# Adding the per-layer gate's bias on VectorE in place of one-row products on TensorE

## The chip, the cores and the metric

The kernel runs on all eight cores of one Trainium2 chip. Each core computes one of the eight batch elements (2048 rows of 1024 channels) with the same program; the cores exchange nothing. The metric is the device time in microseconds of the slowest core.

## What is computed

One decoder layer, cut here to what matters for the change. After the mixers and the FFN, a per-layer gate is put on the row, and a last norm follows:

```
gate_p = jax.nn.sigmoid(rms_norm(x, g_ple_gate[i]) @ w_ple_gate[i] + b_ple_gate[i])
e = rms_norm(p[i] @ w_ple[i], g_ple[i])
x = x + gate_p * e
...
return rms_norm(x, g_final)
```

The bias `b_ple_gate` has 1024 values, one for each output channel. The result has rows on the partitions and channels along the free dimension, so the bias differs along the free dimension and is the same on every partition.

## The kernel before, in words

The 2048 rows are worked in four blocks of 512 (`NB` = 4), each of four tiles of 128 rows. A function `order()` writes one list of steps by hand; each engine walks the same list and issues its own part of each step, in that order. So the list sets the order on every engine's queue, and semaphores say when an instruction may start. Steps of the next block's mixers are slipped in beside the present block's steps through the table `BESIDE`.

A block goes through: the merge of the two mixers (`mg`, eight steps), the output projection (`wo`), the FFN (`ffh`, `ffm`, then down in `dnm` and `dnt`), and the gate stage that the change touches. In the gate stage, for each tile `i` of 128 rows:

- `nt`: TensorE transposes the normed tile (L865), ScalarE copies it to `h2` (L1092).
- `pg`: TensorE multiplies tile `i` with the gate's weights, in two halves of 512 columns, eight products each (L1078), and ends each half with a ninth product that adds the bias: a row of ones times `bpg_sb`, which holds the bias in two of its rows (L1081). The result takes two PSUM banks: 4 and 5 for tiles 0 and 2, 6 and 7 for tiles 1 and 3. ScalarE then takes tanh in place, in PSUM (L1246).
- `px`: VectorE computes (tanh + 1) times the embedding out of PSUM (L1606), which frees the two banks, and adds half of it to the residual row `x_res` (L1610).
- `fq`: ScalarE squares the row and sums it (L1258), GpSimd makes the root (L762, L764).
- `pf`: VectorE multiplies with the root and the final gain (L1620). `po` sends the row out.

The last tile of the last block is worked in two halves of 512 columns (L1243, L1598, L1600, L1254, L1615), since nothing follows it.

TensorE may start `pg` of tile 2 only when `px` of tile 0 has freed banks 4 and 5, and `pg` of tile 3 only when `px` of tile 1 has freed 6 and 7. After the stage, `mg` of the next block uses bank 4 for its first product group `ga`, bank 5 for `pa`, banks 0 and 1 for the first `gb` and `pb`; its second step uses 4, 5, 6, 7. So `ga` of step 0 waits for `px` of tile 2, and `pa` of step 1 waits until VectorE has evicted `pa` of step 0 (L1557), an instruction that stands on VectorE behind the gate stage's last ones (`px` 3 and `pf` 2). TensorE's dense products of the other steps are on L858, of the FFN's down projection on L1040 and L1050.

The order of the gate stage's steps is this part of `order()`:

```
for kind, i in (("nt", 1), ("pg", 0), ("ns", 3), ("nt", 2), ("px", 0), ("pg", 1), ("nt", 3), ("fq", 0), ("px", 1), ("pf", 0), ("pg", 2),
                ("fq", 1), ("px", 2), ("pf", 1), ("pg", 3), ("fq", 2), ("px", 3), ("pf", 2)):
```

Here `ns` is the scaling of a row by its root on VectorE (L1576), ahead of its transpose. Beside the four gate stages stand: in the first, `xq`, `xs` and `xt` of later tiles (the transposed input copied to `hm`, L1092) and four product groups `ua` on `hm`; in the second, one `xt` and four `ua`; in the third and the last, nothing.

## Time and profile before

| | |
|---|---|
| median of 3 runs | 1106.66 us (1103.04, 1106.66, 1107.26) |
| the profiled execution | 1102.95 us; span of its slowest core 1101.4 us |
| spans of the eight cores | 1096.7 to 1101.4 us |
| TensorE | 991.8 us busy, 90% of the span |
| VectorE | 653.2 us, 59% |
| ScalarE | 524.8 us, 48% |
| GpSimd | 145.4 us, 13% |
| mean granted TensorE clock | 0.964 (1 is 2.4 GHz) on the core shown |

The page and the trace are those of core 5, the slowest. A time in a row is counted from the start of its span. A matmul's row lasts longer than the time by which the next one may follow it, since they are pipelined; a row with "x8" runs from the start of the first to the end of the last. What stands in brackets behind a row is how long the engine had been idle and whose work ended that.

### The profile page before, as it was taken

To read this page: it belongs to the slowest core of one execution; us is meant where nothing else is said; L and a number is where in the kernel's file an instruction comes from. 1 tells how busy PE (TensorE), PEld (TensorE's weight loads), DVE (VectorE), ACT (ScalarE), POOL (GpSimd) and SP (SyncE) were. 2 spreads that over 40 slices of the span, in tenths; PEclk is the share of its full clock that TensorE was granted. 3 is DMA by queue.
4 is the path that set the end of the run, shared out by engine and by line. 5 is a ranking of instruction groups with operands and counts; after the bars stand their busy time and mean duration, and the time that the engine had idled before them with its cause. 6 is when DMAs were issued, how large, how long until landed. Compare 5 with 4: busy or idle time off the path is not lost.

```text
span 1101.4 us, 18751 instructions; the slowest of 8 cores (1096.7 to 1101.4 us)
## 1 busy us (share of the span) xinstructions
PE 991.8 (90%) x6016; PEld 483.9 (44%) x6016; DVE 653.2 (59%) x988; ACT 524.8 (48%) x754; POOL 145.4 (13%) x278
## 2 busy tenths in 40 slices
PE   1737959998998989999999999999999999999995
PEld 1224424553443444456444444464444444644442
DVE  4798876526785674856685556647865563411145
ACT  3465664336656463246676552256773432311124
POOL 5110322211111220020011110010000110100011
PEclk9866969999999999999999999999999999999998
DMA  9999899999997629759985649745444477455431
GB/s 203 217 186 169 131 135 241 250 194 226 192 178 230 200 101 285 224 121 235 230 236 154 201 133 276 262 118 189 137 132 146 152 228 249 134 193 154 115 106 77
DMA packets 75839, 202.07 MB, mean 183 GB/s; under 512 B 24416, under 2 KB 26592, under 8 KB 75744
## 3 DMA queue, kind: packets, MB, share of 16 engines
q1 hardware_dynamic: 63216, 159.21, 45.2%
q0 software_dynamic: 11952, 40.80, 25.0%
q8 instruction: 52, 0.85, 0.3%
q10 hardware_dynamic: 576, 0.85, 0.3%
q14 instruction: 43, 0.35, 0.1%
HBM read 203.62 MB, written 43.78 MB: 225 GB/s over the span
## 4 chain that ended last, share of the span: by engine, by line
PE 71%; DVE 10%; issue 8%; ACT 7%; DMA 2%; POOL 1%; DVEq 0%; SPq 0%; ACTq 0%; POOLq 0%
PE ps L858 40%; PE ps L1040 7%; PE ps L1050 5%; PE ps L1013 5%; PE ps L1078 4%; PE ps L1025 4%; PE ps L865 2%; DMA x_res<-x 2%; DVE lcx L1444 2%; PE ps L1062 1%; PE ps L970 1%; ACT hm L1092 1%; PE ps L965 1%; ACT L1092 1%; PE ps L890 1%
## 5 line engine op out<-in xcount | busy, mean ns | idle before, releaser
L858 PE MATMUL ps<-h,slot 128*128 128x512 bf16 x1216 | 269.0, 379 | 0.1
L858 PE MATMUL ps<-hm,slot 128*128 128x512 bf16 x896 | 224.6, 402 | 13.9 <-ACT hm L1092 4.6
L858 PEld LDWEIGHTS ps<-h,slot 128*128 128x128 bf16 x1216 | 118.4, 98 | 142.4 <-issue 1.7
L858 PEld LDWEIGHTS ps<-hm,slot 128*128 128x128 bf16 x896 | 90.1, 102 | 130.6 <-issue 38.6
L1580 DVE TENSOR_TENSOR hid<-ftmp,ps 128x512 bf16<-128x512 f32 x88 | 59.0, 683 | 131.3 <-ACT ftmp L1092 68.7
L1092 ACT ACTIVATE hid<-ps,hcol 128x512 f32<-128x512 f32 x58 | 39.7, 687 | 101.9 <-PE ps L858 101.8
L1040 PE MATMUL ps<-slot,hid 128*128 128x512 bf16 x384 | 87.5, 384 | 0.0
L1092 ACT ACTIVATE ftmp<-ps 128x512 f32<-128x512 f32 x88 | 51.2, 596 | 63.7 <-PE ps L858 55.7
L1444 DVE SCALAR_TENSOR_TENSOR lcx<-a2r,colp_sb,lcx 128x512 f32<-128x512 bf16 (+1 forms) x96 | 74.5, 776 | 10.3
L762 POOL TENSOR_SCALAR rcol<-stat 128x1 f32<-128x1 f32 x79 | 21.9, 277 | 382.1 <-ACT hid L1220 138.5
L1050 PE MATMUL ps<-slot,hid 128*128 128x512 bf16 x320 | 72.3, 379 | 0.0
L757 POOL DMA_DIRECT2D slot<-wall x64 | 35.6, 559 | 270.8 <-PE ps L858 200.4
L1092 ACT ACTIVATE hm<-ps,hcol 128x512 f32<-128x512 f32 x48 | 31.5, 685 | 75.5 <-PE ps L890 44.7
L1557 DVE SCALAR_TENSOR_TENSOR hid<-hid,ps 128x512 f32<-128x512 f32 x48 | 32.6, 684 | 57.0 <-PE ps L858 56.8
L1078 PE MATMUL ps<-slot,h 128*128 128x512 bf16 x256 | 60.5, 379 | 1.5 <-DVE ftmp L1606 1.1
L858 PE MATMUL ps<-A,slot 128*128 128x512 bf16 x256 | 59.5, 379 | 0.0
L1013 PE MATMUL ps<-slot,hid 128*128 128x512 bf16 x256 | 57.5, 379 | 0.9 <-DVE hid L1551 0.5
L1040 PEld LDWEIGHTS ps<-slot,hid 128*128 128x128 bf16 x384 | 37.6, 99 | 45.4 <-issue 2.3
L1220 ACT ACTIVATE hid<-x_res 128x1024 bf16<-128x1024 f32 x32 | 33.7, 1054 | 43.4 <-DVE x_res L1564 25.9
L1585 DVE TENSOR_TENSOR x_res<-x_res,ps 128x512 f32<-128x512 f32 x32 | 21.9, 685 | 48.2 <-PE ps L1050 48.2
L1576 DVE SCALAR_TENSOR_TENSOR xnf<-x_res,rcol,gB 128x1024 bf16<-128x1024 f32 x32 | 41.0, 1281 | 15.5 <-POOL rcol L764 15.5
L858 PE MATMUL ps<-w,slot 128*128 128x512 bf16 x192 | 47.0, 379 | 1.0 <-ACT w L1092 1.0
(204 smaller groups left out, 1371.8 us busy)
## 6 DMA issues: line engine op xcount, KB each, us to landing
slot<-w_bf SPq DMA_DIRECT2D x185, 512.0 KB, 5.1
slot<-wall POOLq DMA_DIRECT2D x63, 512.0 KB, 14.7
w_bf<-slot SPq DMA_DIRECT2D x52, 512.0 KB, 10.8
x_res<-x SPq DMA_DIRECT2D x16, 512.0 KB, 10.7
out<-x_res SPq DMA_DIRECT2D x15, 512.0 KB, 7.3
w_bf<-wall POOLq DMA_DIRECT2D x11, 512.0 KB, 20.2
stmp<-x SPq DMA_DIRECT2D x10, 512.0 KB, 6.0
gB<-gains SPq DMA_DIRECT2D x8, 512.0 KB, 10.1
```

The costliest lines, as they stand in the source:

```text
L757: e.dma_start(out=slots[slot_at[n]][:, 0:size], in_=src[:, 0:size]).then_inc(dcast[slot_at[n]], 16)
L858: mm = e.matmul(bank, lhsT=w[:, c0 + k * step:c0 + k * step + 128], rhs=rhs(k), start=(k == 0), stop=(k == kt - 1))
L1013: mm = e.matmul(bank[:, hf * 512:(hf + 1) * 512], lhsT=blk(hid, k)[:, i * 128:(i + 1) * 128], rhs=w[:, (k % 4) * 512:(k % 4 + 1) * 512], s ...
L1025: mm = e.matmul(bank[:, i * 256:(i + 1) * 256], lhsT=w[:, q * 1024 + k * 128:q * 1024 + (k + 1) * 128], rhs=blk(h2, k)[:, i * 256:(i + 1) ...
L1040: mm = e.matmul(bank, lhsT=blk(hid, k)[:, tt * 128:(tt + 1) * 128], rhs=w[:, (k % 4) * 512:(k % 4 + 1) * 512], start=(k == 0), stop=False)
L1050: mm = e.matmul(bank, lhsT=blk(hid, k)[:, j * 128:(j + 1) * 128], rhs=w[:, (k % 4) * 512:(k % 4 + 1) * 512], start=False, stop=(k == 21))
L1078: e.matmul(half, lhsT=blk(h2, k)[:, i * 128:(i + 1) * 128], rhs=w[:, (k % 4) * 512:(k % 4 + 1) * 512], start=(k == 0), stop=False)
L1092: e.activation(out=out, in_=in_, func=func, **kw).then_inc(drained_by(group), 1)
L1220: e.activation(out=gate_tmp(0).bitcast(BF16), in_=xr_tile(j), func=AF.Square, accum_out=stat[:, w:w + 1]).then_inc(nq_a, 1)
L1444: e.scalar_tensor_tensor(out=acc if k < 3 else xcb[i % 2], in0=ub[:, k:k + TB], scalar=col(C_CONVW + 8 * k + i), in1=acc, op0=ALU.mult, op ...
L1576: e.scalar_tensor_tensor(out=xnf[:, (j % 2) * D:(j % 2 + 1) * D], in0=xr_tile(j), scalar=rcol[:, w:w + 1], in1=gB[:], op0=ALU.mult, op1=AL ...
L1580: e.tensor_tensor(out=blk(hid, i), in0=F(i % 2), in1=bank_of(("fu", b, i)), op=ALU.mult).then_inc(drained_by(("fu", b, i)), 1)
```

## The change

The ninth product of each half goes (32 in all), and with it the row of ones. The bias is loaded as a tile with the same 1024 values on all 128 partitions. A new step `pb` stands ahead of each `px`: VectorE adds the bias tile to the PSUM banks in place (one instruction of 1024 columns, two of 512 for the last tile), and ScalarE's tanh moves from step `pg` to step `pb` and waits for that add. Beside it, the halved copy of the column parameters (`hcol`) goes; the columns that were used halved are halved in place by two instructions in the opening.

```diff
-        for kind, i in (("nt", 1), ("pg", 0), ("ns", 3), ("nt", 2), ("px", 0), ("pg", 1), ("nt", 3), ("fq", 0), ("px", 1), ("pf", 0), ("pg", 2),
-                        ("fq", 1), ("px", 2), ("pf", 1), ("pg", 3), ("fq", 2), ("px", 3), ("pf", 2)):
+        for kind, i in (("nt", 1), ("pg", 0), ("ns", 3), ("nt", 2), ("pb", 0), ("px", 0), ("pg", 1), ("nt", 3), ("fq", 0), ("pb", 1), ("px", 1), ("pf", 0), ("pg", 2),
+                        ("fq", 1), ("pb", 2), ("px", 2), ("pf", 1), ("pg", 3), ("fq", 2), ("pb", 3), ("px", 3), ("pf", 2)):
...
-                    e.dma_start(out=bpg[:], in_=bpg_d).then_inc(dbpg, 16)
+                    e.dma_start(out=bpg[:], in_=bpg_d.broadcast_to([128, D])).then_inc(dbpg, 16)
...
-                            e.matmul(half, lhsT=blk(h2, k)[:, i * 128:(i + 1) * 128], rhs=w[:, (k % 4) * 512:(k % 4 + 1) * 512], start=(k == 0), stop=False)
-                        if b == 0 and i == 0 and hf == 0:
-                            e.wait_ge(dbpg, 16)
-                        mm = e.matmul(half, lhsT=ones_row[:, hf * 128:(hf + 1) * 128], rhs=bpg[:], start=False, stop=True)
+                            mm = e.matmul(half, lhsT=blk(h2, k)[:, i * 128:(i + 1) * 128], rhs=w[:, (k % 4) * 512:(k % 4 + 1) * 512], start=(k == 0), stop=(k == 7))
...
-                elif kind == "pg":
-                    e.wait_ge(*fill_of(("pg", b, i)))
+                elif kind == "pb":
+                    e.wait_ge(bias_v, 4 * b + i + 1)
                     e.activation(out=bank_of(("pg", b, i)), in_=bank_of(("pg", b, i)), func=AF.Tanh, scale=0.5).then_inc(pg_a, 1)
...
-                    ts_(hcol[:], colp[:], 0.5)
+                    ts_(colp[:, C_BIN + 12:C_CONVW], colp[:, C_BIN + 12:C_CONVW], 0.5)
+                    ts_(colp[:, C_BR:C_LAM], colp[:, C_BR:C_LAM], 0.5)
...
+                elif kind == "pb":
+                    if b == 0 and i == 0:
+                        e.wait_ge(dbpg, 16)
+                    by_half = b == NB - 1 and i == 3
+                    for hf, name in enumerate(("pg", "pgh") if by_half else ("pg",)):
+                        bank = bank_of((name, b, i))
+                        e.wait_ge(*fill_of((name, b, i)))
+                        e.tensor_tensor(out=bank, in0=bank, in1=bpg[:, hf * 512:(hf + 1) * 512] if by_half else bpg[:], op=ALU.add).then_inc(bias_v, 1)
```

TensorE's order is otherwise the same, and so are GpSimd's and the DMA queue's.

VectorE in the gate stage of the third block, before. Semaphore `s_root_p` counts GpSimd's roots, `s_pg_a` ScalarE's tanhs; `s_drained` and `s_filled` belong to a PSUM bank. The first row is `ns` 3, then come `px` 0, `px` 1, `pf` 0, `px` 2, `pf` 1 and `px` 3:

```order
L1576 SCALAR_TENSOR_TENSOR xnf<-x_res,rcol,gB 128x1024 [waits s_filled3,s_root_p]
L1606 SCALAR_TENSOR_TENSOR ftmp<-ps,ftmp 128x1024 [waits s_drained1,s_pg_a]
L1610 SCALAR_TENSOR_TENSOR x_res<-ftmp,x_res 128x1024 [waits s_drained5,s_drained4,s_ns_v]
L1606 SCALAR_TENSOR_TENSOR ftmp<-ps,ftmp 128x1024 [waits s_drained3,s_pg_a]
L1610 SCALAR_TENSOR_TENSOR x_res<-ftmp,x_res 128x1024 [waits s_drained7,s_drained5,s_ns_v]
L1620 SCALAR_TENSOR_TENSOR x_res<-x_res,rcol,gD 128x1024 [waits s_root_p]
L1606 SCALAR_TENSOR_TENSOR hid<-ps,hid 128x1024 [waits s_drained1,s_pg_a]
L1610 SCALAR_TENSOR_TENSOR x_res<-hid,x_res 128x1024 [waits s_drained5,s_drained6,s_ns_v]
L1620 SCALAR_TENSOR_TENSOR x_res<-x_res,rcol,gD 128x1024 [waits s_root_p]
L1606 SCALAR_TENSOR_TENSOR hid<-ps,hid 128x1024 [waits s_drained3,s_pg_a]
```

The same place on VectorE after the change, up to `pf` 1:

```order
L1572 SCALAR_TENSOR_TENSOR xnf<-x_res,rcol,gB 128x1024 [waits s_filled3,s_root_p]
L1591 TENSOR_TENSOR ps<-ps,bpg_sb 128x1024 [waits s_filled5]
L1609 SCALAR_TENSOR_TENSOR ftmp<-ps,ftmp 128x1024 [waits s_drained1,s_pg_a]
L1613 SCALAR_TENSOR_TENSOR x_res<-ftmp,x_res 128x1024 [waits s_drained5,s_drained4,s_ns_v]
L1591 TENSOR_TENSOR ps<-ps,bpg_sb 128x1024 [waits s_filled7]
L1609 SCALAR_TENSOR_TENSOR ftmp<-ps,ftmp 128x1024 [waits s_drained3,s_pg_a]
L1613 SCALAR_TENSOR_TENSOR x_res<-ftmp,x_res 128x1024 [waits s_drained7,s_drained5,s_ns_v]
L1620 SCALAR_TENSOR_TENSOR x_res<-x_res,rcol,gD 128x1024 [waits s_root_p]
L1591 TENSOR_TENSOR ps<-ps,bpg_sb 128x1024 [waits s_filled5]
L1609 SCALAR_TENSOR_TENSOR hid<-ps,hid 128x1024 [waits s_drained1,s_pg_a]
L1613 SCALAR_TENSOR_TENSOR x_res<-hid,x_res 128x1024 [waits s_drained5,s_drained6,s_ns_v]
L1620 SCALAR_TENSOR_TENSOR x_res<-x_res,rcol,gD 128x1024 [waits s_root_p]
```

Each add stands directly ahead of the `px` that uses its tanh, and behind all of the tile before it, `pf` of the tile before that included.

ScalarE in the same stage, before. The L1092 rows copy the transposed tiles 1, 2 and 3 (`nt`), L1246 is tanh, L1258 the square of `fq`:

```order
L1092 ACTIVATE h2<-ps 128x8x128 [waits s_filled3]
L1246 ACTIVATE ps<-ps 128x1024 [waits s_filled5]
L1092 ACTIVATE h2<-ps 128x8x128 [waits s_filled2]
L1246 ACTIVATE ps<-ps 128x1024 [waits s_filled7]
L1092 ACTIVATE h2<-ps 128x8x128 [waits s_filled3]
L1258 ACTIVATE ftmp,stat<-x_res 128x1024 [waits s_px_v]
L1246 ACTIVATE ps<-ps 128x1024 [waits s_filled5]
L1258 ACTIVATE ftmp,stat<-x_res 128x1024 [waits s_px_v]
L1246 ACTIVATE ps<-ps 128x1024 [waits s_filled7]
L1258 ACTIVATE hid,stat<-x_res 128x1024 [waits s_px_v]
```

The same place on ScalarE after the change:

```order
L1088 ACTIVATE h2<-ps 128x8x128 [waits s_filled3]
L1088 ACTIVATE h2<-ps 128x8x128 [waits s_filled2]
L1242 ACTIVATE ps<-ps 128x1024 [waits s_bias_v]
L1088 ACTIVATE h2<-ps 128x8x128 [waits s_filled3]
L1254 ACTIVATE ftmp,stat<-x_res 128x1024 [waits s_px_v]
L1242 ACTIVATE ps<-ps 128x1024 [waits s_bias_v]
L1254 ACTIVATE ftmp,stat<-x_res 128x1024 [waits s_px_v]
L1242 ACTIVATE ps<-ps 128x1024 [waits s_bias_v]
L1254 ACTIVATE hid,stat<-x_res 128x1024 [waits s_px_v]
L1242 ACTIVATE ps<-ps 128x1024 [waits s_bias_v]
```

Each tanh has moved one or two instructions back, behind the square of the tile before it, and waits for VectorE's adds (`s_bias_v`) where it waited for TensorE.

## Rows read from the trace of the kernel before

**Rows 1.** The page, busy time, share of the span and instructions of each engine.

```profile
PE 991.8 (90%) x6016; PEld 483.9 (44%) x6016; DVE 653.2 (59%) x988; ACT 524.8 (48%) x754; POOL 145.4 (13%) x278
```

**Rows 2.** Groups of instructions by line: count, busy us, mean ns of one, idle before.

```profile
L1081 PE MATMUL ps<-bpg_sb,ones_row 128*128 128x512 bf16 x32 | 12.1, 379 | 0.0
L1585 DVE TENSOR_TENSOR x_res<-x_res,ps 128x512 f32<-128x512 f32 x32 | 21.9, 685 | 48.2 <-PE ps L1050 48.2
```

**Rows 3.** Stretches: length, busy PE, PEld, DVE, ACT, POOL, then granted clock, DMA.

```profile
658.00:868.00 210.00, 208.00 (x1167) 101.06 (x1166) 131.58 (x213) 104.69 (x149) 13.60 (x29) 1.00 0.58 181
...
888.00:1070.00 182.00, 180.30 (x912) 87.35 (x911) 57.99 (x72) 41.65 (x67) 9.48 (x25) 1.00 0.56 178
```

**Rows 4.** Timeline of TensorE, third gate stage: start us, us, instruction.

```profile
873.72 0.38 PE L1081 MATMUL ps<-bpg_sb,ones_row 128*128 128x512 bf16 x1
...
886.49 1.89 PE L858 MATMUL ps<-hm,slot 128*128 128x512 bf16 x8
...
894.26 1.03 PE L858 MATMUL ps<-w,slot 128*128 128x512 bf16 x4
```

**Rows 5.** Timeline of VectorE, third gate stage.

```profile
873.46 1.28 DVE L1576 SCALAR_TENSOR_TENSOR xnf<-x_res,rcol,gB 128x1024 bf16<-128x1024 f32 x1 [0.85 <-POOL rcol L764]
875.32 1.23 DVE L1606 SCALAR_TENSOR_TENSOR ftmp<-ps,ftmp 128x1024 f32<-128x1024 f32 x1 [0.57 <-ACT ps L1246]
...
884.39 1.22 DVE L1606 SCALAR_TENSOR_TENSOR hid<-ps,hid 128x1024 f32<-128x1024 f32 x1
885.85 1.23 DVE L1610 SCALAR_TENSOR_TENSOR x_res<-hid,x_res 128x1024 f32<-128x1024 f32 x1 [0.24 <-DVE hid L1606]
887.00 1.28 DVE L1620 SCALAR_TENSOR_TENSOR x_res<-x_res,rcol,gD 128x1024 f32<-128x1024 f32 x1
```

**Rows 6.** Timeline of ScalarE, third gate stage: tanh of tile 0.

```profile
874.20 1.01 ACT L1246 ACTIVATE ps<-ps 128x1024 f32<-128x1024 f32 x1 [0.92 <-PE ps L1081]
```

**Rows 7.** Timelines of the first gate stage: VectorE, TensorE, ScalarE, TensorE.

```profile
394.84 1.28 DVE L1576 SCALAR_TENSOR_TENSOR xnf<-x_res,rcol,gB 128x1024 bf16<-128x1024 f32 x1 [0.85 <-POOL rcol L764]
...
405.48 1.89 PE L1078 MATMUL ps<-slot,h 128*128 128x512 bf16 x8 [1.10 <-DVE ftmp L1606]
...
410.54 1.02 ACT L1092 ACTIVATE hm<-ps 128x1024 bf16<-128x1024 bf16 x1
...
411.81 8.36 PE L858 MATMUL ps<-hm,slot 128*128 128x512 bf16 x38 [1.84 <-ACT hm L1092]
```

**Rows 8.** Timelines around the second gate stage: ScalarE, then TensorE.

```profile
647.94 1.02 ACT L1092 ACTIVATE h<-ps 128x1024 bf16<-128x1024 bf16 x1
648.85 1.06 ACT L1258 ACTIVATE ftmp<-x_res 128x1024 bf16<-128x1024 f32 x1
...
657.04 1.89 PE L858 MATMUL ps<-hm,slot 128*128 128x512 bf16 x8
...
664.81 1.03 PE L858 MATMUL ps<-w,slot 128*128 128x512 bf16 x4
```

**Rows 9.** Timelines of the last gate stage: VectorE, ScalarE, VectorE.

```profile
1074.67 1.28 DVE L1576 SCALAR_TENSOR_TENSOR xnf<-x_res,rcol,gB 128x1024 bf16<-128x1024 f32 x1 [0.85 <-POOL rcol L764]
...
1086.03 0.59 ACT L1243 ACTIVATE ps<-ps 128x512 f32<-128x512 f32 x1
...
1089.40 0.68 DVE L1598 SCALAR_TENSOR_TENSOR hid<-ps,hid 128x512 f32<-128x512 f32 x1
```

**Rows 10.** TensorE after two idle times: timeline, then stretches (PE busy, clock, DMA).

```profile
274.47 3.27 PE L858 MATMUL ps<-hm,slot 128*128 128x512 bf16 x8 [3.06 <-DVE stmp L1489]
...
275.00:279.00 4.00, 4.00 (x15) 0.71 0.97 199
...
411.00:415.00 4.00, 3.19 (x15) 1.00 0.97 366
```

**Rows 11.** VectorE's timeline in the opening, and the bias's DMA (KB, us to landing).

```profile
14.45 2.48 DVE L1428 SCALAR_TENSOR_TENSOR lcx<-x_res,rcol,gA 128x1024 bf16<-128x1024 f32 x2 [2.99 <-DMA gA<-gains]
...
bpg_sb<-bpg POOLq DMA_DIRECT2D x1, 128.0 KB, 3.1
```

More of the change, by code:

```diff
@@ L389, in build_nc @@
     gains_d = din("gains", [5, D])
-    bpg_d = din("bpg", [128, 512])
+    bpg_d = din("bpg", [1, D])
     wrbd_d = din("wr_bd", [128, 8 * 128])
@@ L470, in build_nc @@
         colp = sb("colp_sb", [128, NCOL], F32)
-        hcol = sb("hcol", [128, NCOL], F32)
         dcol = sb("dcol", [128, 32], F32)
@@ L546, in build_nc @@
         ang, scr = s5_in[:].bitcast(F32)[:, 0:16 * NTAB], h2_f[:, 0:16 * NTAB]
-        SET_V = {"init": 11, "logm": 12, "theta": 17, "theta8": 22, "ang": 24, "lam": 26, "angle": 30, "mag": 32, "cos": 35, "pow": 38, "cprime": 61, "E": 69, "half": 75, "out": 81}
+        SET_V = {"init": 9, "logm": 10, "theta": 15, "theta8": 20, "ang": 22, "lam": 24, "angle": 28, "mag": 30, "cos": 33, "pow": 36, "cprime": 59, "E": 67, "half": 73, "out": 79}
         SET_P = {"E": 1, "CB": 2, "state": 3, "sel": 6}
@@ L597, in hc @@
         def hc(c):
-            return hcol[:, c:c + 1]
+            return colp[:, c:c + 1]
         def pair3(ap, h):
@@ L1306, in dve @@
                     zero(halo[:])
-                    zero(ones_row[:])
-                    for hf in range(2):
-                        e.wait_ge(set_v, done)
-                        zero(ones_row[32 * hf:32 * hf + 1, hf * 128:(hf + 1) * 128], 1.0)
                     zero(crt[:])
```

15 lines of the change are left out of this document (7 added, 8 removed).

## The prediction, made before the changed kernel ran

> **What bounds the kernel now.** I read the busy shares first, then the stretches between the gate stages, then the timelines of the four gate stages engine by engine. Over the whole span TensorE is the fullest engine, 90% against 59% for VectorE [rows 1]. The stretches behind the second and the third gate stage show it more sharply: TensorE is busy 208.0 of 210 us and 180.3 of 182, at the full clock of 2.4 GHz [rows 3]. So a delay of TensorE at the end of a gate stage has at most 2.0 and 1.7 us of idle time behind it to be made up in, and otherwise goes through to the end. That makes the change a question of four places, and the average share of VectorE says nothing on them. In a gate stage the reader should look at two things: when VectorE's product with the embedding (L1606) frees a pair of banks, and whether TensorE is already waiting. In the third stage TensorE doesn't wait: its rows carry no idle time in brackets [rows 4]. In the first it already does: tile 3 starts 1.10 us late, behind L1606, and the next products 1.84 us late, behind ScalarE's copy to `hm` [rows 7].
>
> **What goes.** 32 products [rows 2]. Eight products follow one another in 1.89 - 0.38 = 1.51 us for seven steps [rows 2, 7], 0.216 us a step. So 32 x 0.216 = 6.9 us of TensorE, 1.73 us in each stage, if TensorE is what each stage waits for.
>
> **What comes.** One add of 128x1024 in PSUM for each tile, between product and tanh. No row shows VectorE writing PSUM. Its nearest row is the 128x512 add out of PSUM, 685 ns [rows 2]; the 128x1024 operation with one PSUM input takes 1.22 us [rows 5], and I take that value, since it has the same width and source. Lower bound 1.01 us: ScalarE's in-place pass over the same banks [rows 6]. Upper bound 1.37 us: two of the 685 ns adds. A hand-over between engines costs 0.11 us: tanh ends at 875.21, L1606 starts at 875.32 [rows 5, 6]. So from the start of an add to the start of L1606 of the same tile 1.22 + 0.11 + 1.01 + 0.11 = 2.45 us. From L1606 to L1610 1.46 us; from L1610 to the next instruction 1.15, that is 0.08 less than its duration, and so 1.20 behind the gain's product L1620 (1.28) [rows 5].
>
> The order decides the rest. VectorE's queue has tile by tile: add, L1606, L1610, `pf` of the tile before. It stands still while ScalarE works on the tanh, since the next add is queued behind L1606. From the add of tile 0 to that of tile 1: 2.45 + 1.46 + 1.15 = 5.06 us. From tile 1 to 2 and 2 to 3 with `pf` between: 6.26 us. TensorE needs 16 x 0.216 = 3.46 us for a tile. VectorE with ScalarE becomes the bound of the stage.
>
> **Third stage** (nothing beside it). The first add follows the last row scaling: 873.46 + 1.20 = 874.66 [rows 5]. The sums are there by then: the last product starts 2 x 0.216 before 873.72, and TensorE to ScalarE took 0.48 us from that start [rows 4, 6], which gives 873.77. Adds at 874.66, 879.72, 885.98, 892.24. ScalarE's square of the tile before ends just as the second add does (881.0) and costs nothing. L1606 of tile 2 runs from 888.43 to 889.65, and `ga` of the next block can start at 889.76; it started at 886.49 [rows 4]: 3.27 us late. VectorE then has L1606 of tile 3 at 894.69, L1610 at 896.15, `pf` 2 at 897.30, and only at 898.50 the eviction of `pa` (0.69), which frees bank 5 at 899.30. `pa` of the second merge step started at 894.26 [rows 4]. TensorE, 36 products after 889.76, would be there at 897.5. So **5.04 us late**. From there on a merge step has 28 products, 6.0 us, for three VectorE instructions of 0.69: the backlog is gone.
>
> **Second stage** (24 `ua` products stand ahead of the third transpose). Four removed products put that transpose's copy at 647.94 - 0.86 = 647.08; square at 647.99, tanh of tile 1 at 649.05 [rows 8]. With the same steps: L1606 of tile 1 at 650.17, in time for tile 3; add 2 at 653.98, L1606 of tile 2 ends at 657.65, `ga` at 657.76 against 657.04; add 3 at 660.24, eviction of `pa` at 666.50, next `pa` at 667.30 against 664.81 [rows 8]: **2.49 us late**.
>
> **First stage.** Add 0 at 394.84 + 1.20 = 396.04 [rows 7]; another row scaling (1.28) stands between tiles 0 and 1, so add 1 at 402.30, tile 3 on TensorE at 406.08 against 405.48, add 2 at 408.56, its tanh at 409.89. The copy to `hm` now stands behind that tanh: 410.82 against 410.54 [rows 7]. `ua` is **0.28 us late**; ScalarE and VectorE catch up during the four `ua`.
>
> **Last stage.** Same order as the third, 1201.21 us later (1074.67 against 873.46) [rows 5, 9]. The add of the last tile's first half starts at 1093.45, ends at 1094.14, tanh of 0.59 us, L1598 at 1094.95 against 1089.40 [rows 9]. What follows is as before: **5.55 us late**.
>
> Sum: 0.28 + 2.49 + 5.04 + 5.55 = 13.4 us, with the 6.9 us of products already credited. The profiled execution's 1102.95 becomes 1116.3. That execution and one of the three runs lie at 1103, the other two at 1107; their middle is 1104.85, 1.8 under the median shown. I forecast from the middle: **1118.2 us**.
>
> **What costs nothing.** The second halving instruction of the opening and the removed memsets: VectorE stands 2.99 us idle for a DMA soon after [rows 11]. The wider bias DMA was 128 KB and landed in 3.1 us [rows 11]; twice that, issued a down projection ahead of the first add, would delay one add once if that cover were gone. If the opening's cover were gone, it would cost about one small instruction, 0.3 us.
>
> Bounds: 3 + 2 + 4 + 3.5 adds lie on the four chains. At 1.01 us each the sum falls by 2.6, at 1.37 it rises by 1.9. If the idle 2.0 and 1.7 us of the stretches take up delay, up to 3.7 come back.
>
> **The rivals.** (1) *TensorE stays the bound* and the change is faster: 24 x 0.216 = 5.2 us in three stages, and in the last 1.73 less an add of 0.69 and a hand-over, 0.9. 1104.85 - 6.1 = 1098.8. For it: 90% against 59%, and no TensorE wait in the third stage. Against it: it holds only while VectorE's step from tile to tile stays under TensorE's 3.9 us (16 products and a transpose), and by its queue it is 6.26. Chance 0.05. The Trainium skill, Perfetto Trace Analysis, section Identifying the Most-Contended Engine, has the engine of highest occupancy unloaded first, and by that rule alone this rival would be the forecast; the rows of the single stage speak against it.
>
> (2) *The backlog never reaches TensorE*, only the tail pays: -5.2 + 5.55, that is 1105.2, no change. It needs tile 2's banks freed by 886.5 - 1.7 = 884.8 in the third stage, where the steps give 889.65. Chance 0.07.
>
> (3) *The clock falls at the new gaps.* Behind 3.06 us idle eight products took 3.27 us in place of 1.89, and the granted clock read 0.71, a mix of 2.4 and 1.2 GHz; behind 1.84 us it stayed at 1.00 [rows 7, 10]. The largest new gap is 889.76 - 886.96 = 2.8 us, between the two. A fall costs 1.4 us; at `ga` of the third stage the wait of 1.8 us ahead of `pa` covers it, so one or two falls that count: 1119.6 to 1121.0. Chance 0.10. The Trainium skill, TensorE: Matmul & The Clock Gate, section on how oscillation bites in real kernels, says that an idle gap can bring the half clock back and that the price is paid anew at each. By that rule the sum would be 14.8 to 16.2.
>
> **How the numbers follow.** Forecast 0.78, rivals 0.05, 0.07, 0.10. Range 1111 to 1125: below 1103.0 + 13.4 - 2.6 - 2.8 (most of what can come back), above 1107.3 + 13.4 + 1.9 + 2.8. It leaves out rivals 1 and 2 and little else. About 0.5% (5.5 us) is what a measurement here tells from no change: faster 0.05, same 0.07, slower 0.88.
>
> **What would show it.** Adds of about 1.2 us; 6.3 us from add 2 to add 3 in the third and last stage; TensorE idle some 2.8 us ahead of `ga` and 1.8 ahead of the second `pa` of the fourth block, released by VectorE; the last half's L1598 5.5 us later against its stage's start. Wrong if TensorE goes through the three hand-overs without idle time, if the adds take well under 1 us, or if the lateness of a stage is gone before the next.

## The result, and the profile after

The changed kernel is slower: the ratio to the kernel before is 1.0135, 95% interval 1.0117 to 1.0152. On the kernel before's 1105 us that is 14.9 us (12.9 to 16.8). The profiled execution took 1118.24 us (span 1116.7, on core 0) against 1102.95. The median over all six executions of the changed kernel is 1159.83 us, because in three of them one die ran at a lower clock; the comparison leaves those out, and the other three took 1118.24, 1119.69 and 1121.75 us.

The page of the changed kernel, its line of busy times (answers to [rows 1]), and three lines of its groups:

```profile
PE 987.4 (88%) x5984; PEld 480.2 (43%) x5984; DVE 671.2 (60%) x1003; ACT 526.1 (47%) x754; POOL 146.2 (13%) x278
...
L857 PE MATMUL ps<-hm,slot 128*128 128x512 bf16 x896 | 224.4, 402 | 18.5 <-DVE hid L1607 4.9
```

```profile
L1077 PE MATMUL ps<-slot,h 128*128 128x512 bf16 x256 | 58.5, 379 | 7.3 <-DVE ftmp L1607 6.9 <-issue 0.2
...
L1591 DVE TENSOR_TENSOR ps<-ps,bpg_sb 128x1024 f32<-128x1024 f32 x15 | 18.4, 1225 | 0.0
...
L1591 DVE TENSOR_TENSOR ps<-ps,bpg_sb 128x512 f32<-128x512 f32 x2 | 1.3, 692 | 0.0
```

TensorE has 32 products less to do, and a lower busy share. The gate's products (L1077) now wait 7.3 us, 6.9 of them behind VectorE's product with the embedding (L1607, L1606 before). In VectorE's list of the changed kernel above, this product stands as L1609; its L1572, L1609, L1613 and L1620 are L1569, L1607, L1611 and L1621 in the trace. One add of 1024 columns inside PSUM takes 1.225 us, one of 512 columns 0.692. Both engines' shares of busy time moved by two points or less; nothing in them tells of 15 us.

Where the time went shows when the execution is cut at the first gate product of each stage. On each core's timeline of TensorE this gives five segments; the mean over the eight cores of the profiled execution, in us:

| segment | before | after | difference | predicted |
|---|---|---|---|---|
| start to first gate stage | 388.07 | 389.67 | 1.6, but see below | 0 |
| first to second | 242.00 | 243.12 | 1.12 | 0.28 |
| second to third | 236.78 | 239.21 | 2.43 | 2.49 |
| third to last | 201.21 | 206.22 | 5.01 | 5.04 |
| last to the end of the span | 30.59 | 36.25 | 5.66 | 5.55 |

The last three segments agree between cores within 0.2 us. The first one differs from core to core by up to 5.8 us in one and the same execution, so one execution says little about it.

The third stage, on core 0: VectorE's timeline (answers to [rows 5]):

```profile
878.08 1.28 DVE L1569 SCALAR_TENSOR_TENSOR xnf<-x_res,rcol,gB 128x1024 bf16<-128x1024 f32 x1 [0.85 <-POOL rcol L763]
879.28 1.23 DVE L1591 TENSOR_TENSOR ps<-ps,bpg_sb 128x1024 f32<-128x1024 f32 x1
881.72 1.22 DVE L1607 SCALAR_TENSOR_TENSOR ftmp<-ps,ftmp 128x1024 f32<-128x1024 f32 x1 [1.21 <-ACT ps L1242]
883.19 1.23 DVE L1611 SCALAR_TENSOR_TENSOR x_res<-ftmp,x_res 128x1024 f32<-128x1024 f32 x1 [0.25 <-DVE ftmp L1607]
884.33 1.23 DVE L1591 TENSOR_TENSOR ps<-ps,bpg_sb 128x1024 f32<-128x1024 f32 x1
...
890.57 1.23 DVE L1591 TENSOR_TENSOR ps<-ps,bpg_sb 128x1024 f32<-128x1024 f32 x1
893.00 1.22 DVE L1607 SCALAR_TENSOR_TENSOR hid<-ps,hid 128x1024 f32<-128x1024 f32 x1 [1.20 <-ACT ps L1242]
...
896.80 1.22 DVE L1591 TENSOR_TENSOR ps<-ps,bpg_sb 128x1024 f32<-128x1024 f32 x1
...
903.03 1.28 DVE L1550 SCALAR_TENSOR_TENSOR hid<-hid,ps 128x512 f32<-128x512 f32 x2
```

TensorE's timeline of the second stage (answers to [rows 8]), then of the third (answers to [rows 4]), both on core 0:

```profile
659.96 1.89 PE L857 MATMUL ps<-hm,slot 128*128 128x512 bf16 x8 [2.28 <-DVE hid L1607]
...
669.46 1.02 PE L857 MATMUL ps<-w,slot 128*128 128x512 bf16 x4 [1.57 <-DVE hid L1550]
...
883.09 3.61 PE L1077 MATMUL ps<-slot,h 128*128 128x512 bf16 x16 [0.45 <-DVE ftmp L1607]
888.13 3.61 PE L1077 MATMUL ps<-slot,h 128*128 128x512 bf16 x16 [1.43 <-DVE ftmp L1607]
894.37 3.45 PE L857 MATMUL ps<-hm,slot 128*128 128x512 bf16 x8 [2.62 <-DVE hid L1607]
...
903.86 1.02 PE L857 MATMUL ps<-w,slot 128*128 128x512 bf16 x4
```

The reader is to see the starts of the adds: 879.28, 884.33, 890.57, 896.80, so steps of 5.05, 6.24 and 6.23 us; inside each, 1.2 us in which VectorE waits for the tanh. TensorE needs 3.46 us of products and a transpose for a tile, so each pair of banks comes later than the last: it waits 0.45, then 1.43, then 2.62 us (`ga`, 894.37). After 2.62 us of idle time the eight products of `ga` took 3.45 us in place of 1.89: the clock had fallen to its lower level (the granted clock from 894 to 898 is 0.57, a mix of 2.4 and 1.2 GHz). That cost nothing here, since the eviction of `pa` (903.03) came late enough to cover it; in the second stage, where `ga` kept its clock on this core, the wait of 1.57 us ahead of `pa` stands open.

The other cores show that it cost nothing. In the second stage the clock fell at `ga` on six cores, behind 2.27 us (here core 1), and in the third on three, behind 2.62; the cores with a fall and those without have the same second-to-third segment (239.18 to 239.22 us) and, but for 0.2 us on core 6, the same third-to-last one (206.19 to 206.21).

```profile
655.37 3.27 PE L857 MATMUL ps<-hm,slot 128*128 128x512 bf16 x8 [2.27 <-DVE hid L1607]
```

The two long stretches behind the second and the third stage (answers to [rows 3]; length, busy PE, PEld, DVE, ACT, POOL, then granted clock):

```profile
660.00:872.00 212.00, 208.48 (x1161) 100.76 (x1161) 134.72 (x215) 105.33 (x149) 13.14 (x29) 1.00 0.58 178
906.00:1078.00 172.00, 170.30 (x859) 82.55 (x858) 49.95 (x64) 37.20 (x59) 7.46 (x20) 1.00 0.52 166
```

TensorE is as full as before behind the gate stages (3.5 and 1.7 us idle, of which 1.6 is the wait ahead of `pa` of the second stage). There is no room there to make a delay good.

The last stage, VectorE's timeline (answers to [rows 9]; the stage's first gate product was at 1080.42):

```profile
1085.48 1.22 DVE L1591 TENSOR_TENSOR ps<-ps,bpg_sb 128x1024 f32<-128x1024 f32 x1
...
1103.19 1.29 DVE L1591 TENSOR_TENSOR ps<-ps,bpg_sb 128x512 f32<-128x512 f32 x2
1104.67 0.69 DVE L1599 SCALAR_TENSOR_TENSOR hid<-ps,hid 128x512 f32<-128x512 f32 x1 [0.18 <-ACT ps L1239]
```

L1599 starts 24.25 us behind the stage's first product. Before it was 18.58 (1089.40 less 1070.82): 5.67 us later.

The first stage is where the prediction missed. TensorE's timeline there (answers to [rows 7]), first on core 0, then on core 1, and core 1's stretch with the granted clock (the number ahead of the last two):

```profile
408.08 3.61 PE L1077 MATMUL ps<-slot,h 128*128 128x512 bf16 x16 [2.63 <-DVE ftmp L1607]
...
414.02 8.79 PE L857 MATMUL ps<-hm,slot 128*128 128x512 bf16 x40 [1.88 <-ACT hm L1088]
```

```profile
402.29 5.30 PE L1077 MATMUL ps<-slot,h 128*128 128x512 bf16 x16 [2.63 <-DVE ftmp L1607]
...
409.41 8.79 PE L857 MATMUL ps<-hm,slot 128*128 128x512 bf16 x40 [1.37 <-ACT hm L1088]
```

```profile
402.00:406.00 4.00, 3.71 (x11) 1.47 (x12) 3.71 (x4) 1.15 (x2) 0.74 (x2) 0.64 0.00 0
```

Both cores wait the same 2.63 us ahead of tile 3. On core 1 the sixteen products then took 5.30 us, 1.69 more, at a granted clock of 0.64, a mix of 2.4 and 1.2 GHz; on core 0 they took 3.61. Six of the eight cores show the fall and have first-to-second segments of 243.3 to 243.5 us; cores 0 and 2 don't, and have 242.3 and 242.1.

### The profile page after: what moved, and what is told of

The parts are those of the page before. It is cut to its first block, busy times and chain, and to the rows that moved or that the text cites. A ratio compares the mean times of both kernels' runs of the same rounds, so it can differ in the third digit from the quotient of the medians.

```text
span 1116.7 us, 18718 instructions; the slowest of 8 cores (1112.1 to 1116.7 us)
## 1 busy us (share of the span) xinstructions
PE 987.4 (88%) x5984; PEld 480.2 (43%) x5984; DVE 671.2 (60%) x1003; ACT 526.1 (47%) x754; POOL 146.2 (13%) x278
## 4 chain that ended last, share of the span: by engine, by line
PE 65%; DVE 13%; issue 9%; ACT 8%; DMA 2%; POOL 1%; DVEq 1%; SPq 0%; ACTq 0%; POOLq 0%
PE ps L857 39%; PE ps L1039 7%; PE ps L1049 5%; PE ps L1012 5%; PE ps L1024 4%; DVE lcx L1437 2%; DMA x_res<-x 2%; PE ps L864 1%; PE ps L1061 1%; DVE ps L1591 1%; ACT ps L1242 1%; PE ps L969 1%; ACT hm L1088 1%; PE ps L889 1%; PE ps L964 1%
## 5 line engine op out<-in xcount | busy, mean ns | idle before, releaser
L1088 ACT ACTIVATE hid<-ps,colp_sb 128x512 f32<-128x512 f32 x58 | 39.6, 686 | 97.4 <-PE ps L857 97.4
L1088 ACT ACTIVATE hm<-ps,colp_sb 128x512 f32<-128x512 f32 x48 | 31.4, 684 | 77.7 <-PE ps L889 46.7
L1077 PE MATMUL ps<-slot,h 128*128 128x512 bf16 x256 | 58.5, 379 | 7.3 <-DVE ftmp L1607 6.9
L1569 DVE SCALAR_TENSOR_TENSOR xnf<-x_res,rcol,gB 128x1024 bf16<-128x1024 f32 x32 | 41.0, 1281 | 15.5 <-POOL rcol L763 15.5
```

What stands on the lines that cost most here:

```text
L1077: mm = e.matmul(half, lhsT=blk(h2, k)[:, i * 128:(i + 1) * 128], rhs=w[:, (k % 4) * 512:(k % 4 + 1) * 512], start=(k == 0), stop=(k == 7))
L1088: e.activation(out=out, in_=in_, func=func, **kw).then_inc(drained_by(group), 1)
L1569: e.scalar_tensor_tensor(out=xnf[:, (j % 2) * D:(j % 2 + 1) * D], in0=xr_tile(j), scalar=rcol[:, w:w + 1], in1=gB[:], op0=ALU.mult, op1=AL ...
```

## The experiments

The theory: VectorE's queue, with the tanh inside it, steps by 6.24 us a tile, and frees the banks and evicts `pa` too late. Rivals: TensorE's own work is the bound after all; the new place of the tanh in ScalarE's queue costs; the opening's edits cost; the banks, held through add, tanh and product, are what costs, not the queue. All kernels were cut at the same places. The table has the mean of each segment over the eight cores of the profiled execution, in us, and the ratio of the times; the letters are used below.

| kernel | first to second | second to third | third to last | last to end | ratio to before (95%) |
|---|---|---|---|---|---|
| before | 242.00 | 236.78 | 201.21 | 30.59 | 1 |
| after | 243.12 | 239.21 | 206.22 | 36.25 | 1.0135 (1.0117 to 1.0152) |
| A adds and products | 242.25 | 240.11 | 206.21 | 36.23 | 1.0147 (1.0128 to 1.0166) |
| B no add | 240.28 | 236.65 | 202.72 | 33.39 | 1.0022 (1.0007 to 1.0038) |
| C neither | 240.75 | 235.09 | 199.66 | 29.71 | 0.9958 (0.9937 to 0.9979) |
| D sums in SBUF | 244.91 | 239.55 | 207.90 | 36.34 | 1.0194 (1.0176 to 1.0211) |
| E half width | 240.84 | 238.16 | 204.78 | 34.93 | 1.0065 (1.0050 to 1.0080) |
| F no add, tanh early | 238.54 | 235.12 | 199.69 | 29.72 | 0.9942 (0.9926 to 0.9957) |
| G new order | 241.64 | 235.04 | 200.77 | 32.70 | 0.9995 (0.9983 to 1.0006) |
| H new order, sums in SBUF | 242.21 | 235.06 | 199.69 | 32.89 | 1.0001 (0.9991 to 1.0010) |
| I as H, products in the last stage | 242.05 | 235.04 | 199.72 | 30.61 | 0.9979 (0.9966 to 0.9992) |
| J as I, square moved | 239.15 | 235.04 | 199.75 | 30.60 | 0.9964 (0.9952 to 0.9977) |

**A. The products kept beside the adds.**

```diff
-                            mm = e.matmul(half, lhsT=blk(h2, k)[:, i * 128:(i + 1) * 128], rhs=w[:, (k % 4) * 512:(k % 4 + 1) * 512], start=(k == 0), stop=(k == 7))
+                            e.matmul(half, lhsT=blk(h2, k)[:, i * 128:(i + 1) * 128], rhs=w[:, (k % 4) * 512:(k % 4 + 1) * 512], start=(k == 0), stop=False)
...
+                        mm = e.matmul(half, lhsT=ident_bf[:], rhs=bpg[:, hf * 512:(hf + 1) * 512], start=False, stop=True)
```

> The changed kernel with the 32 products kept beside VectorE's add (identity by the broadcast tile, so the bias is added twice). It puts 32 x 0.216 = 6.9 us of TensorE's work back. If VectorE's chain of add, tanh and products sets the gate stages (the prediction's reason), TensorE has the time for them while it waits: +0.9 in the second stage, where products stand ahead of the third transpose, up to 0.4 in each other stage, so 1 to 2 us over the changed kernel, and the segments from the third stage to the last and from the last to the end within 0.5 of the changed kernel's 206.2 and 36.3. If TensorE is what the gate stages wait for even after the change: 6.9 us over it, 1.7 in each segment.

Measured: 1.3 us over the changed kernel by the ratios; 206.21 and 36.23 us in the last two segments, as in the changed kernel to 0.02, and 0.90 more from the second stage to the third. From the first to the second it is 0.87 less, because the added products leave a gap of 1.72 us in place of 2.63 ahead of tile 3, and no core's clock fell. So 6.9 us of TensorE's work can be put back into the changed kernel for 0.9 us, in the one stage where products stand ahead of a transpose that others wait for. TensorE is not the bound of the changed gate stage. First rival out. (This kernel adds the bias twice.)

**B. No add. F. No add, and the tanh back ahead of the square.** B leaves `pb`'s add out, and with it the bias, and lets the tanh wait for the products; F also puts `pb` directly behind `pg` in the list.

```diff
-                    e.wait_ge(bias_v, 4 * b + i + 1)
+                    e.wait_ge(*fill_of(("pg", b, i)))
                     e.activation(out=bank_of(("pg", b, i)), in_=bank_of(("pg", b, i)), func=AF.Tanh, scale=0.5).then_inc(pg_a, 1)
...
-                        e.tensor_tensor(out=bank, in0=bank, in1=bpg[:, hf * 512:(hf + 1) * 512] if by_half else bpg[:], op=ALU.add).then_inc(bias_v, 1)
```

> The changed kernel without the add: the bias is left out, the tanh waits for the products directly but keeps its new place in ScalarE's queue, behind the square of the tile before. If the add is what costs: a tile's step is then the tanh 1.01, the two products 2.46, the square 0.95 and three hand-overs, 4.75 in place of 6.26 us, which by the same sums as in the prediction puts ga and pa of the third stage 0.3 us ahead of the kernel before; about 2 us faster than before in all, 1103 (1100 to 1105), 14 to 19 under the changed kernel. If the tanh's new place is what costs: 1110 or more. If the opening's edits cost the 1.6 us by which the first gate stage started later in the changed kernel, the eight cores' mean start of the first gate product stays at 389.7 here (388.1 before).

> The changed kernel without the add (bias left out), with the tanh back ahead of the square of the tile before. It differs from the kernel before without its products only in the opening (halving in place, wide bias DMA). If the tanh's place behind the square is what made the kernel without the add 7.8 us slower than that one: segments 240.8, 235.1, 199.7 and 29.7, each within 0.3, and a time 4 to 5 us under before. If something else of the change costs (the opening's edits, the wide tile): the rest stays, 2 us or more in a segment or in the start of the first stage.

B was expected 2 us faster than before and is 2.4 slower (0.8 to 4.2). It is 12.5 us under the changed kernel by the ratios, so the add is the larger part, but not all. VectorE's timeline of B in the third stage shows why:

```profile
880.59 1.23 DVE L1599 SCALAR_TENSOR_TENSOR ftmp<-ps,ftmp 128x1024 f32<-128x1024 f32 x1 [2.26 <-ACT ps L1242]
...
885.54 1.23 DVE L1599 SCALAR_TENSOR_TENSOR hid<-ps,hid 128x1024 f32<-128x1024 f32 x1 [1.06 <-ACT ps L1242]
...
890.49 1.23 DVE L1599 SCALAR_TENSOR_TENSOR hid<-ps,hid 128x1024 f32<-128x1024 f32 x1 [1.06 <-ACT ps L1242]
```

The step is 4.95 us (4.75 was expected), longer than TensorE's 3.9, and each wait is for the tanh, which now stands behind the square of the tile before, and that behind VectorE's second product. VectorE and ScalarE wait for one another in turn. F, with the tanh ahead of the square, has C's last three segments within 0.03 us. So the place behind the square costs 1.74 + 1.53 + 3.03 + 3.67 = 10.0 us (B less F), most of it in the two stages with nothing beside them. In the changed kernel's order of VectorE's queue this place is no choice: the add stands behind the tile before, so the tanh that waits for it can't be earlier. Where the add is put back (after less B: 2.84 + 2.56 + 3.50 + 2.86), it costs 11.8 us.

F's first segment was expected at 240.8 and is 238.5, so that by the ratio F is 6.4 us (4.8 to 8.2) under before in place of 4 to 5. The expectation took F to differ from C in the opening alone. But in F's list the steps beside tile 1, which prepare a later tile of the input, also come ahead of the tanh of tile 1. VectorE's timeline of the first stage, C and then F, each on core 1 (the stage's first gate product was at 389.62 and 392.70):

```profile
400.90 1.28 DVE L1425 SCALAR_TENSOR_TENSOR lcx<-stmp,rcol,gA 128x1024 bf16<-128x1024 f32 x1 [3.31 <-POOL rcol L764]
402.10 1.22 DVE L1603 SCALAR_TENSOR_TENSOR ftmp<-ps,ftmp 128x1024 f32<-128x1024 f32 x1
```

```profile
401.54 1.28 DVE L1421 SCALAR_TENSOR_TENSOR lcx<-stmp,rcol,gA 128x1024 bf16<-128x1024 f32 x1 [0.86 <-POOL rcol L763]
403.25 1.22 DVE L1599 SCALAR_TENSOR_TENSOR ftmp<-ps,ftmp 128x1024 f32<-128x1024 f32 x1 [0.43 <-ACT ps L1242]
```

In C VectorE waits 3.31 us for the root of that later tile, whose square stands behind the tanh on ScalarE, and the product of tile 1 is queued behind it; counted from the stage's start, F makes this product 1.93 us earlier. TensorE then doesn't wait ahead of tile 3 (1.54 us in C) and waits 1.37 us in place of 1.84 for `hm`, which is 2.0 of the 2.2 us. No run changed this place by itself.

**C. Neither products nor adds** (the kernel before with its ninth products taken out).

> The kernel before without its 32 products and with no add: the bias is left out, all else as before. It measures what the removed products were worth where nothing takes their place. By the prediction's credit: 6.9 us faster than before if TensorE bounds all four stages; less where the first stage already waits for VectorE and ScalarE, so 5 us (3.5 to 6.9), 1100. If the gate stages were bound by VectorE already before the change: within 1.5 us of before, and the credit was wrong.

Measured: 1.25 + 1.69 + 1.55 + 0.88 = 5.4 us in the segments, 4.6 (2.3 to 7.0) by the ratio. With nothing put in their place, the products are worth their 0.216 us each where TensorE is the bound, 1.69 and 1.55 us of the 1.73 in the second and third stage, and less in the first and the last, where another engine ends the wait.

So the change is 5.4 us gained by the products, 7.8 lost by the tanh's new place in the list (B less C: the 10.0 behind the square, less the 2.2 of F's first segment) and 11.8 lost by the add: 14.2, the sum of the four segments. The split holds in this order of steps only. Taken out last, from A to the changed kernel, the products are worth 0.9 us in the second stage, and nothing in the sum of the four segments (824.80 us in both), since TensorE waits where they stood and the longer wait of the first stage brings the fall of the clock.

**D. The sums written to SBUF** (as bf16), the order of all queues unchanged.

```diff
-                        e.tensor_tensor(out=bank, in0=bank, in1=bpg[:, hf * 512:(hf + 1) * 512] if by_half else bpg[:], op=ALU.add).then_inc(bias_v, 1)
+                        e.tensor_tensor(out=gs(i)[:, cols], in0=bank_of((name, b, i)), in1=bpg[:, cols], op=ALU.add).then_inc(drained_by((name, b, i)), 1)
```

> The changed kernel with the add's result written to a tile in SBUF instead of back into the banks; tanh and product read it there, and the add itself frees the banks. The order of every queue is unchanged. If what makes TensorE late is VectorE's queue (the eviction of pa stands behind a 6.26 us step for each tile): the idle time ahead of tile 3 and ahead of ga goes, but pa of the second merge step stays late by 5.0 in the third stage and the last tail by 5.5, so only the first stage's clock falls come back: 1 to 2 us under the changed kernel, about 1118. If what makes it late is that the banks are held through add, tanh and product, 3.7 us longer than the add alone: about 13 us under the changed kernel, 1106 or less.

Slower than the changed kernel, by 6.5 us by the ratios: neither theory's number came. TensorE's timeline in the third stage, core 0, where the stage began 0.14 us later than in the changed kernel:

```profile
892.06 1.89 PE L860 MATMUL ps<-hm,slot 128*128 128x512 bf16 x8 [2.38 <-DVE hid L1595]
...
900.06 1.89 PE L860 MATMUL ps<-hm,slot 128*128 128x512 bf16 x8 [1.80 <-ACT hid L1091]
904.07 1.36 PE L860 MATMUL ps<-w,slot 128*128 128x512 bf16 x4 [2.13 <-DVE hid L1554]
905.23 3.29 PE L860 MATMUL ps<-hm,slot 128*128 128x512 bf16 x7
```

No gate product of this stage waits, and `ga` comes 2.5 us earlier. But `pa` of the second merge step starts at 904.07, in the changed kernel at 903.86: the time is set by VectorE's queue, whatever happens to the banks. TensorE now waits three times shortly ahead of it, and the clock is down when it goes on (seven products in 3.29 us). In the first stage the wait moved to the copy to `hm`, 4.38 us, and all eight cores' clocks fell. The earlier banks bought idle time in places where a fall of the clock is not covered. The cores tell what the falls cost. In the third stage core 5 alone kept its clock behind `pa`, and its third-to-last segment is 206.51 us, 0.3 over the changed kernel; on the other seven it is 208.05 to 208.22. In the second stage core 5 alone had the fall behind `pa`: 240.93 us against 239.30 to 239.42. In the first stage no core kept its clock, and on core 5 the forty products took 11.60 us in place of 8.79; by that estimate its 245.19 us would be 242.4. Without the falls the segments are then within some 0.3 us of the changed kernel's, although the banks come free 2.4 us earlier (behind the add of 1.22 us in place of the 3.66 up to the product's end; the 3.7 us of the expectation hold the add itself). So in this order it is the queue that makes TensorE late, not the banks. The surplus is 3.9 us in the segments and 6.5 by the ratio; where the 2.6 us between them come from is open.

**E. The add over half of the columns.**

```diff
-                        bank = bank_of((name, b, i))
+                        bank = bank_of((name, b, i))[:, 0:256 if by_half else 512]
```

> The changed kernel with the add over half of the columns only (512 of 1024, in the last tile 256 of 512 each): the bias of the other half is left out. Each add falls from 1.22 to about 0.69 us, tanh and queue order stay. If the add's own duration is on the path: the prediction counts 12.5 adds on the four chains, so 12.5 x 0.53 = 6.6 us under the changed kernel, 1.6 in the second segment, 2.1 in the third, 1.9 in the last; and the gap ahead of tile 3 of the first stage shrinks from 2.63 to about 1.6, so no clock fall there. If it is the hand-overs and not the width that count: within 2 us of the changed kernel.

By the ratios it is 7.7 us under the changed kernel, near the 6.6 and the missing fall that were expected. By the segments it is 6.1, and of those 2.28 came in the first (one core's clock fell where six had, behind a gap of 1.95 us, not 1.6), and 1.05, 1.44 and 1.32 in the others, each some two thirds of what was expected. VectorE's timeline, with the adds of tiles 1, 2 and 3, tells why:

```profile
878.86 0.69 DVE L1591 TENSOR_TENSOR ps<-ps,bpg_sb 128x512 f32<-128x512 f32 x1
881.20 1.22 DVE L1607 SCALAR_TENSOR_TENSOR ftmp<-ps,ftmp 128x1024 f32<-128x1024 f32 x1 [1.64 <-ACT ps L1242]
...
885.00 0.69 DVE L1591 TENSOR_TENSOR ps<-ps,bpg_sb 128x512 f32<-128x512 f32 x1
...
890.70 0.69 DVE L1591 TENSOR_TENSOR ps<-ps,bpg_sb 128x512 f32<-128x512 f32 x1
```

From tile 2 to tile 3 the step is 5.70 us, 0.53 shorter than in the changed kernel. From tile 1 to tile 2 it is 6.14, only 0.10 shorter: the shorter add no longer covers ScalarE's square, and the tanh comes 1.64 us after VectorE is ready. In the third stage the clock came on top: five cores' clock fell behind the 2.09 us ahead of `ga`, and their third-to-last segment is 204.90 to 205.01 us, against 204.41 to 204.51 on the other three.

**G. A new order of VectorE's queue. H. The same with the sums in SBUF.** `px` is cut into its two products, `px` and `py`; the next tile's add stands between them; the gain's products (`pf`) of tiles 1 to 3 go behind the next block's first merge steps.

```diff
-        for kind, i in (("nt", 1), ("pg", 0), ("ns", 3), ("nt", 2), ("pb", 0), ("px", 0), ("pg", 1), ("nt", 3), ("fq", 0), ("pb", 1), ("px", 1), ("pf", 0), ("pg", 2),
-                        ("fq", 1), ("pb", 2), ("px", 2), ("pf", 1), ("pg", 3), ("fq", 2), ("pb", 3), ("px", 3), ("pf", 2)):
+        for kind, i in (("nt", 1), ("pg", 0), ("ns", 3), ("nt", 2), ("pb", 0), ("px", 0), ("pg", 1), ("nt", 3), ("pb", 1), ("py", 0), ("fq", 0), ("px", 1), ("pg", 2),
+                        ("pb", 2), ("py", 1), ("fq", 1), ("px", 2), ("pf", 0), ("pg", 3), ("pb", 3), ("py", 2), ("fq", 2), ("px", 3), ("py", 3)) + ((("pf", 1), ("pf", 2)) if n == NB else ()):
```

> The changed kernel with VectorE's queue reordered: the add of the next tile between the two products of this one, the gain's product of tile 0 behind the first product of tile 2, those of tiles 1 to 3 after the first merge steps of the next block (in the last stage, after tile 3's products); ScalarE's tanh so comes ahead of the square of the tile before. The sums stay in the banks. If the order of VectorE's queue is what costs: by the prediction's durations ga of the third stage starts 0.3 us earlier than in the kernel before and pa of the second merge step doesn't wait, so the segments 242.0, 236.8, 201.2 of before are met within 1 us each; the last stage pays 1.6 us, since VectorE there works without a gap to the end; 1104 to 1107. If the work added to VectorE (16 adds, 20 us) costs wherever it stands: 5 us or more over before.

> The same order, and the sums written to SBUF, so that the add frees the banks. If order and banks are all that costs: ga of the third stage starts as soon as TensorE is free, 1.5 us earlier than in the kernel before, so that the segments are those of the kernel with neither (240.8, 235.1, 199.7) within 0.5 each, and the last stage pays 1.6 us (32.2 in place of 30.6); 3 us faster than before, 1102. If the sums in SBUF cost by themselves, as the 21 us of the kernel with only that edit could say: as much slower than the reordered kernel with sums in the banks as that one was against the changed kernel, 6 us.

G has the same adds as the changed kernel and is 15.5 us faster by the ratios: it equals the kernel before. The segment from the second stage to the third is C's to 0.05, the one from the third to the last 0.44 better than before, and the last stage pays 2.1 us (1.6 expected). H has C's segment from the third stage to the last too, 199.69 against 199.66. But H was expected 3 us faster than before and only equals it: its first segment is 1.4 us and its last stage 0.7 us over what was expected. VectorE's and then TensorE's timeline of H in the third stage:

```profile
875.06 1.22 DVE L1598 TENSOR_TENSOR hid<-ps,bpg_sb 128x1024 bf16<-128x1024 f32 x1
876.19 1.22 DVE L1621 SCALAR_TENSOR_TENSOR x_res<-ftmp,x_res 128x1024 f32<-128x1024 f32 x1
877.52 1.22 DVE L1614 SCALAR_TENSOR_TENSOR ftmp<-hid,ftmp 128x1024 f32<-128x1024 bf16 x1
878.67 1.22 DVE L1598 TENSOR_TENSOR hid<-ps,bpg_sb 128x1024 bf16<-128x1024 f32 x1
```

```profile
874.63 7.07 PE L1083 MATMUL ps<-slot,h 128*128 128x512 bf16 x31
881.54 1.89 PE L863 MATMUL ps<-hm,slot 128*128 128x512 bf16 x8
...
889.51 1.03 PE L863 MATMUL ps<-w,slot 128*128 128x512 bf16 x4
```

The tanh now runs while VectorE makes the second product of the tile before. From the second tile on VectorE doesn't wait for it, a tile takes 3.61 us (875.06 to 878.67; more where `pf` 0 stands between), and TensorE goes from the gate's products to `ga` and `pa` without idle time. The 20 us of VectorE's work cost nothing in the two middle stages. In G, with the sums in the banks, the segment from the third stage to the last is 1.1 us over H's: in this order the banks do count, a little. H's first stage is told with I and J.

**I. As H, with the products of the kernel before in the last stage. J. As I, with ScalarE's square of tile 1 behind what stands beside tile 3.**

```diff
-                        ("pb", 2), ("py", 1), ("fq", 1), ("px", 2), ("pf", 0), ("pg", 3), ("pb", 3), ("py", 2), ("fq", 2), ("px", 3), ("py", 3)):
+                        ("pb", 2), ("py", 1), ("px", 2), ("pf", 0), ("pg", 3), ("fq", 1), ("pb", 3), ("py", 2), ("fq", 2), ("px", 3), ("py", 3)):
```

> The last kernel for the first three gate stages, and in the last stage the 8 products of the kernel before in place of the adds (identity by the broadcast tile), in the order of the kernel before. If VectorE bounds the tail and TensorE the rest: segments 240.8, 235.1, 199.7 and 30.6, 4.5 us faster than before, 1100.5, ratio 0.996. If the last stage is TensorE's: no faster than the kernel with adds in all four stages.

> The kernel with adds, sums in SBUF and the new order in three stages and products in the last, and ScalarE's square of tile 1 moved behind what stands beside tile 3. In that kernel's first stage the copy to hm stands behind tanh and square, TensorE waits 2.95 us for it and its clock then falls on every core. With the square behind it the copy starts 1.1 to 1.35 us earlier, a gap of 1.6 us at which no core's clock has fallen so far: 1.3 + 1.7 = 3.0 us off the first segment, 239.0 in place of 242.1; the others stay at 235.0, 199.7, 30.6. About 5 us faster than before, ratio 0.995. If the gap is not what makes the clock fall, the 1.3 us alone: 240.8, ratio 0.997.

I has the kernel before's last segment back, 30.61, 2.3 us under H: in the last stage an add isn't covered. Its first segment is not the 240.8 expected, and by the ratio I is 2.3 us faster than before, not 4.5. TensorE's timeline of the first stage, I on core 2, then J on core 1:

```profile
409.40 10.48 PE L865 MATMUL ps<-hm,slot 128*128 128x512 bf16 x40 [2.95 <-ACT hm L1100]
```

```profile
410.73 8.79 PE L865 MATMUL ps<-hm,slot 128*128 128x512 bf16 x40 [1.73 <-ACT hm L1100]
```

In I the copy to `hm` stands behind tanh and square, TensorE waits 2.95 us, and on all eight cores the clock fell; here forty products took 10.48 us in place of 8.79. In J the gap is 1.73 us, no clock fell, and the first segment is 2.9 us shorter (3.0 expected). J beats both kernels: 0.9964 (0.9952 to 0.9977), 4.0 us under the kernel before (5 expected), and 1.5 us in the segments over F, which has no bias to add at all.

**The opening.** The five segments add up to a core's span. If the last four are taken to repeat from one execution to the next, which one profiled execution of a kernel can't show, a core's span less the four gives its first segment in every execution. Over the executions compared, the kernels with the opening of before have 389.8 us (504 values, standard deviation 2.4), those with the changed opening 390.2 (472 values). The 1.6 us of the one execution is then some 0.5 us, with an error of 0.15 if cores are independent.

## Why the prediction came out as it did

- *TensorE is what the stretches behind the gate stages wait for, and a delay goes through.* Held: 2.43 and 5.01 us arrive undiminished at the next stage.
- *The credit of 6.9 us.* The sum is said to have it in, but the chains that are summed hold only 0.86 us of it, the four products ahead of the transpose in the second stage; the other chains start at a row scaling of VectorE's that no removed product moves. The runs bear out the chains: putting the products back costs 0.90 us in that stage and no more than 0.02 in the two behind it (A). The 6.9 us are what the products are worth where nothing takes their place, and there 5.4 were measured (C).
- *The add: 1.22 us by the nearest row.* 1.225 us in PSUM, 1.22 out to SBUF; with a half width 0.692.
- *The steps of 5.06 and 6.26 us.* 5.05, 6.24 and 6.23. That the square costs nothing held for the full add and by a hair: with the add gone or halved it comes onto the path (B, E).
- *Third, second and last stage late by 5.04, 2.49, 5.55.* 5.01, 2.43, 5.66.
- *The first stage late by 0.28.* This step failed. On the two cores without a fall it is 0.1 to 0.3, as worked out. On the other six it is 1.3 to 1.5, because the clock fell behind the 2.63 us ahead of tile 3. The prediction had that wait in its own sum (tile 3 at 406.08), took its start as the only thing that mattered, and priced no fall there. It named the fall as its third rival with the largest new gap at 2.8 us, and expected it at `ga`, where it did come, on six cores in the second stage and on three in the third, and was covered, as the prediction said of the third; where it cost, it had not looked. The mean over cores is 0.84 us more than the term.
- *The opening costs nothing or 0.3.* About 0.5 by the spans.
- *What would show it.* The adds and the steps came as named. TensorE's 2.8 us ahead of `ga` are 2.62; the 1.8 us ahead of the second `pa` are some 1.56 on the five cores whose clock held and nothing on core 0, where the fall took them up.
- *The sum of 13.4.* The segments give 14.2, the opening 0.5 more; the ratio says 14.9 (12.9 to 16.8). The time of 1118.2 us stood against 1118.24, 1119.69 and 1121.75; that it meets the first of them to 0.04 is luck, since the sum is about 1.4 us short and its base, 1104.85, was the middle of runs from 1103 to 1107. The third rival's 1119.6 to 1121.0 lies among the same three times, so the whole time can't tell the two apart; the segments do.

The first rival is out by A: putting TensorE's work back costs almost nothing. The Trainium skill, Perfetto Trace Analysis, section Identifying the Most-Contended Engine, has the engine of highest occupancy optimized first, though it wants TensorE judged by other measures than the matmuls' busy share. By the busy shares alone this change should have gained; C shows that the gain it promises was there (4.6 us by the ratio), and the trace shows that inside the gate stage another engine set the pace as soon as it had one more operation a tile. The same page's section Optimization Strategy says that a kernel can have regimes whose most-contended engine changes over time; the trace agrees, with TensorE busy 208.48 of 212.00 us behind the second gate stage and idle up to 2.62 us behind VectorE inside the third. H shows the queue's order at work: the adds cost nothing in the two middle stages once they fill VectorE's waits (G, with the sums in the banks, loses 1.1 us to C in one of them). The second rival is out by the segments: the backlog reached TensorE in every stage. The third, the clock, came true in part: it cost 0.8 us in the mean over cores, at another place than it was looked for.

## What to carry to other kernels

Work moved off the fullest engine must be set against the step from tile to tile of the stage it goes to: add up one tile's chain on the engines that hand it to and fro, waits included, and compare it with the fullest engine's tile. In an in-order queue an operation put between two engines costs its own length, the hand-over, and the place of whatever stood behind it; the same operation, placed where that queue already waits, was free here in the two middle stages, and not in the last, where it cost 2.1 us. And each new idle time of TensorE, also one that is made good later, should be looked at for a fall of the clock.
